# Layer 1's inverse norms from layer 0's finished rows, brought to the partition groups through DRAM

**Trace summary.** The page is one execution under the profiler, slowest core; times in us unless marked ns, Lnnn a source line. Parts: engine busy times, 40 slices in busy tenths (PEclk is TensorE's granted clock), DMA queues, the critical chain, the costliest instruction groups (busy, mean ns, idle before and its releaser), DMA issues.

```text
span 938.2 us, 16037 instructions; the slowest of 8 cores (936.7 to 938.2 us)
## 1 busy us (share of the span) xinstructions
PE 918.3 (98%) x4579; PEld 436.4 (47%) x4670; DVE 588.3 (63%) x992; ACT 426.5 (45%) x1103; POOL 430.5 (46%) x376
## 2 busy tenths in 40 slices
PE   7999999999999999999999999999999999999997
PEld 4554444444444444444444444444444444444443
DVE  3575787968778786886845455463545644555435
ACT  4263554363463535445264354544545355353312
POOL 6333435553443454435546463543535535355342
PEclk9999999999999999999999999999999999999999
DMA  8998353395244143425969434144243333431142
GB/s 174 184 199 226 112 147 129 100 166 180 68 154 116 69 135 112 158 68 120 228 157 191 137 113 135 70 134 112 97 129 111 119 86 119 108 136 45 57 147 112
DMA packets 61878, 120.98 MB, mean 129 GB/s; under 512 B 6608, under 2 KB 35536, under 8 KB 61792
## 3 DMA queue, kind: packets, MB, share of 16 engines
q1 hardware_dynamic: 52880, 103.04, 35.9%
q0 software_dynamic: 8912, 16.91, 12.2%
HBM read 103.28 MB, written 33.55 MB: 146 GB/s over the span
## 4 chain that ended last, share of the span: by engine, by line
PE 93%; DVE 2%; issue 2%; DMA 1%; ACT 1%; POOL 0%; DVEq 0%; POOLq 0%; ACTq 0%
PE psG L444 56%; PE psO L588 21%; PE psG L545 12%; PE psG L558 2%; PE psG L588 1%; DMA Win<-win 1%; DVE tmpw L799 1%; ACT xs L624 1%; DMA ring<-x 1%; POOL small L956 0%; PE psG L522 0%; DVE hT L733 0%; ACT tmpo L699 0%; PE psG L567 0%; PE psG L488 0%
## 5 line engine op out<-in xcount | busy, mean ns | idle before, releaser
L444 PE MATMUL psG<-hT,Win 128*128 128x512 bf16 (+1 forms) x2533 | 564.9, 376 | 4.4 <-DMA Win<-win 0.9
L444 PEld LDWEIGHTS psG<-hT,Win 128*128 128x128 bf16 x2592 | 250.6, 98 | 284.9 <-issue 3.8
L992 POOL TENSOR_TENSOR ring<-ring,tmpo 128x1024 f32<-128x1024 f32 x60 | 147.9, 2465 | 83.7 <-DVE tmpo L921 83.6
L699 ACT ACTIVATE tmpo<-psO 128x1024 f32<-128x1024 f32 x60 | 61.3, 1021 | 123.1 <-PE psO L588 123.0
L588 PE MATMUL psO<-Wout,yT 128*128 128x512 bf16 x504 | 115.1, 379 | 0.4
L986 POOL TENSOR_TENSOR small<-small 128x1 f32<-128x1 f32 x64 | 42.8, 668 | 156.9 <-DVE small L897 154.0
L545 PE MATMUL psG<-Wv,hT 128*128 128x512 bf16 x504 | 112.5, 379 | 0.6 <-DVE tmpa L852 0.2
L624 ACT ACTIVATE xs<-ring,small 128x256 bf16<-128x256 f32 x224 | 93.5, 498 | 26.1 <-POOL small L956 26.1
L588 PE MATMUL psO<-Win,yT 128*128 128x512 bf16 x450 | 103.8, 379 | 0.7
L672 ACT ACTIVATE vbuf<-psG,small 128x512 bf16<-128x512 f32 x64 | 46.3, 773 | 119.3 <-DVE small L837 119.3
L981 POOL TENSOR_TENSOR yT<-tmpa,tmps 128x512 bf16<-128x512 f32 x64 | 80.6, 1270 | 32.8 <-DVE tmps L843 32.4
(11 more groups left out here) (87 smaller groups left out, 780.7 us busy)
## 6 DMA issues: line engine op xcount, KB each, us to landing
ring<-x SPq DMA_DIRECT2D x72, 512.0 KB, 5.9
ring<-x SPq DMA_DIRECT2D x224, 128.0 KB, 3.9
x<-ring SPq DMA_DIRECT2D x32, 512.0 KB, 3.1
out<-ring SPq DMA_DIRECT2D x31, 512.0 KB, 2.8
Win<-win POOLq DMA_DIRECT2D x8, 512.0 KB, 14.0
Win<-winz POOLq DMA_DIRECT2D x8, 512.0 KB, 14.5
Wout<-wout POOLq DMA_DIRECT2D x4, 512.0 KB, 24.3
Wv<-winv POOLq DMA_DIRECT2D x4, 512.0 KB, 16.0
```

Source lines behind the costliest of these rows:

```text
L444: i = e.matmul(out=dst, lhsT=Win[:, slot, dk, :], rhs=rhs[:, dk, :], start=(dk == 0), stop=(dk == 7))
L699: e.activation(out=tmpo[nOut[s] % 2][:, :], in_=pso(k, j), func=AF.Square, scale=RD, accum_out=c_pss(k, j)).then_inc(a_po, 1)
L992: e.tensor_tensor(out=x_in[:, :], in0=x_in[:, :], in1=tmpo[n % 2][:, :], op=ALU.add).then_inc(g_add, 1)
```

**Old kernel.**

| | before |
|---|---|
| time, median of 3 executions | 942.69 us (lowest 941.58) |
| span of the profiled execution, slowest core | 938.2 us |
| TensorE matmul (PE) busy | 918.3 us, 98% |
| TensorE weight load (PEld) busy | 436.4 us, 47% |
| VectorE (DVE) busy | 588.3 us, 63% |
| ScalarE (ACT) busy | 426.5 us, 45% |
| GpSimd (POOL) busy | 430.5 us, 46% |
| share of PE in the chain that ended last | 93% |

**Task.**

```python
def rmsnorm(x, g):
    y = x * lax.rsqrt(jnp.mean(x * x, axis=-1, keepdims=True) + EPS)
    return y * g

for i in range(2):
    h = rmsnorm(x, pre_norm[i])
    # layer 0: h @ w_in -> gated width-3 convolution and causal pooling, @ w_out
    # layer 1: h @ w_in -> u, v, z; v layer-normed and mixed in chunks of 128, u * v * silu(z), @ w_out
    m = even_layer(h, ...) if i == 0 else odd_layer(h, ...)
    x = x + rmsnorm(m, post_norm[i])
```

**Change tried.** Layer 1 no longer has the steps sq, ssum and var. In their place layer 0 has a step sqn for each of its four row groups u of a block: once the residual add has finished the rows in the ring, ScalarE squares the 128 x 1024 tile into tmpo and sums each row into one column. After the fourth, GpSimd adds the epsilon and takes the power -0.5 (rn), and SyncE stores the 128 x 4 result in a DRAM tensor rn (rst). A block of layer 1 loads it in four DMAs into the 128 x 16 columns that pre reads (rld), so that each of the four partitions of a row has the value. The rows wait in the ring for their sqn before they are replaced, and xs is now counted by pre in place of sq.

```diff
         last = n == NB
         def nxt(*kinds):
-            return [] if last else [(kind, n, i) for kind, i in kinds]
+            return [] if last else [(kind, n, i) for kind, i in kinds
+                                    if n < NT or kind not in ("sq", "ssum", "var")]
+
+        def own(u, q=p):
+            return [("sqn", q, u)] if 0 <= q < NT else []
         def prv(*kinds):
             return [] if p < 0 else [(kind, p, i) for kind, i in kinds]
-        head = []
+        head, first = [], []
         if k >= 2:
             head += [("st", k - 2, 3)]
+            if k - 2 < NT:
+                first = [("sqn", k - 2, 3), ("rn", k - 2, 0), ("rst", k - 2, 0)]
+        if NT <= n < NB:
+            head += [("rld", n, 0)]
         head += nxt(("ldp", 2), ("ldp", 3))
         mid1 = prv(("st", 0), ("ldr", 2))
         mid2 = prv(("st", 1), ("ldr", 3))
...
         elif layer_of(k) == 0:
             st += head
-            st += [("A", k, 0)] + nxt(("sq", 0), ("sq", 1))
+            st += [("A", k, 0)] + first + nxt(("sq", 0), ("sq", 1))
             st += [("B", k, 0)] + prv(("out", 0)) + nxt(("ssum", 0), ("var", 0)) + prv(("pvar", 0)) + [("conv", k, 0)]
             st += prv(("pst", 0)) + mid1
-            st += [("A", k, 1)] + nxt(("pre", 0), ("pre", 1)) + [("conv", k, 1)]
+            st += [("A", k, 1)] + own(0) + nxt(("pre", 0), ("pre", 1)) + [("conv", k, 1)]
             st += prv(("out", 1), ("pvar", 1)) + nxt(("sq", 2)) + prv(("pst", 1)) + mid2
             if k == 2:
                 st += [("mask", 2, 0)]
             if k == NT - 1:
                 st += [("wuz", k, h) for h in range(3)]
             st += [("B", k, 1)] + nxt(("sq", 3), ("tr", 0))
-            st += [("A", k, 2)] + nxt(("ssum", 1), ("var", 1), ("tr", 1))
+            st += [("A", k, 2)] + own(1) + nxt(("ssum", 1), ("var", 1), ("tr", 1))
             st += prv(("out", 2), ("pvar", 2)) + [("conv", k, 2)] + [("setup1", 2, 0), ("setup2", 2, 0)] * (k == 2)
             st += prv(("pst", 2)) + mid3 + nxt(("pre", 2), ("pre", 3)) + [("B", k, 2)]
             if k == NT - 1:
                 st += [("wuz", k, h) for h in range(3, 6)]
-            st += [("A", k, 3)] + nxt(("tr", 2), ("tr", 3), ("gm", 0))
+            st += [("A", k, 3)] + own(2) + nxt(("tr", 2), ("tr", 3), ("gm", 0))
             st += prv(("out", 3), ("pvar", 3)) + [("conv", k, 3)] + prv(("pst", 3)) + [("B", k, 3)]
             if k == 2:
                 st += [("wv", 2, 0)]
...
         else:
             st += head
-            st += [("V", k, 0), ("vn", k, 0)] + nxt(("sq", 0))
-            st += [("V", k, 1), ("vn", k, 1)] + nxt(("sq", 1))
+            st += [("V", k, 0), ("vn", k, 0)] + first
+            st += [("V", k, 1), ("vn", k, 1)]
             st += [("out", p, 0), ("pvar", p, 0), ("pst", p, 0)] + mid1 + [("V", k, 2), ("vn", k, 2)]
-            st += [("V", k, 3), ("vn", k, 3)] + nxt(("ssum", 0), ("var", 0)) + [("out", p, 1), ("pvar", p, 1)]
+            st += [("V", k, 3), ("vn", k, 3)] + [("out", p, 1), ("pvar", p, 1)]
             st += [("H", k, 0), ("pst", p, 1)] + mid2 + [("S", k, 0), ("yh", k, 0)] + nxt(("pre", 0))
             st += [("S", k, 1), ("H", k, 1), ("yh", k, 1)] + nxt(("pre", 1))
-            st += [("S", k, 2), ("H", k, 2), ("yh", k, 2)] + nxt(("tr", 0), ("sq", 2))
-            st += [("out", p, 2), ("pvar", p, 2)] + nxt(("tr", 1), ("sq", 3)) + [("pst", p, 2)] + mid3
+            st += [("S", k, 2), ("H", k, 2), ("yh", k, 2)] + nxt(("tr", 0))
+            st += [("out", p, 2), ("pvar", p, 2)] + nxt(("tr", 1)) + [("pst", p, 2)] + mid3
             st += [("ldr", k, 2), ("ldr", k, 3)] * last
-            st += [("S", k, 3), ("H", k, 3), ("yh", k, 3)] + nxt(("ssum", 1), ("var", 1))
+            st += [("S", k, 3), ("H", k, 3), ("yh", k, 3)]
             st += [("S", k, 4), ("H", k, 4), ("yh", k, 4)] + nxt(("pre", 2))
             st += [("S", k, 5), ("H", k, 5), ("yh", k, 5)] + nxt(("pre", 3), ("tr", 2))
             st += ([("out", p, 3), ("pvar", p, 3)] + nxt(("tr", 3), ("gm", 0)) + [("pst", p, 3)]) * (not last)
...
+    rn_d = dt("rn", [NT, 128, 4], F32, kind="Internal").ap()
...
+        c_nss = lambda k, u: small[:, 354 + par(k) * 8 + u:355 + par(k) * 8 + u]
+        c_nr = lambda k: small[:, 358 + par(k) * 8:362 + par(k) * 8]
-        nSq, nVar, nPre, nTr, nA, nB, nV, nH, nS, nOut, nSt = [
-            _numbered((kind,)) for kind in ("sq", "var", "pre", "tr", "A", "B", "V", "H", "S", "out", "st")]
+        nSq, nVar, nPre, nTr, nA, nB, nV, nH, nS, nOut, nSt, nSqn, nRn = [
+            _numbered((kind,)) for kind in ("sq", "var", "pre", "tr", "A", "B", "V", "H", "S", "out", "st", "sqn", "rn")]
-        nXs = nSq
+        nXs = nPre
...
                         e.wait_ge(d_xs, nPre["pre", k, u])
                 else:
                     e.wait_ge(*stored["st", k, u])
+                    if k < NT:
+                        e.wait_ge(a_sqn, nSqn["sqn", k, u])
 
             for s in ORDER:
                 kind, k, u = s
+                if kind == "rst":
+                    e.wait_ge(g_rn, nRn["rn", k, 0])
+                    e.dma_start(out=rn_d[k, :, :], in_=c_nr(k)).then_inc(s_rst[par(k)], 16)
+                if kind == "rld":
+                    e.wait_ge(s_rst[par(k)], 16 * ((k - NT) // 2 + 1))
+                    if k >= NT + 2:
+                        e.wait_ge(a_xs, nPre["pre", k - 2, 3])
+                    for a in range(4):
+                        e.dma_start(out=c_r(k, 0, 16)[32 * a:32 * a + 32, :].rearrange("j (g u) -> j g u", g=4),
+                                    in_=rn_d[k - NT, :, :].rearrange("(g j) u -> j g u", j=32)
+                                    ).then_inc(s_rld[par(k)], 16)
                 if kind in ("ldp", "ldr"):
                     ti = max(k, 0) % NT
                     rows = HAL if k < 0 else 128
...
                     rows = HAL if k < 0 else 128
                     e.wait_ge(*loaded("ldp", k, j))
 
-                    q = next((q for q in nXs if nXs[q] == nXs[s] - 4), None)
+                    q = next((q for q in nXs if nXs[q] == nXs["pre", k, j] - 4), None)
                     if q is not None and q[1] < NPE:
                         e.wait_ge(p_tr, nTr["tr", q[1], q[2]])
                     elif q is not None:
                         e.wait_ge(d_tr, nTr["tr", q[1], q[2]] - 4 * NPE - 1)
                     if k >= NPE:
                         for g in range(4):
-                            i = e.activation(out=xs[(nXs[s] - 1) % 4][:, g * 256:(g + 1) * 256],
+                            i = e.activation(out=xs[(nXs["pre", k, j] - 1) % 4][:, g * 256:(g + 1) * 256],
                                              in_=row("ldp", k, j)[:, g * 256:(g + 1) * 256], func=AF.Square,
                                              scale=RD, accum_out=c_ss(k, 4 * j + g, 4 * j + g + 1))
                         i.then_inc(a_sq, 1)
                         continue
-                    e.activation(out=xs[(nXs[s] - 1) % 4][0:rows, :], in_=row("ldp", k, j)[0:rows, :], func=AF.Square,
+                    e.activation(out=xs[(nXs["pre", k, j] - 1) % 4][0:rows, :], in_=row("ldp", k, j)[0:rows, :], func=AF.Square,
                                  scale=RD, accum_out=c_ss(k, j, j + 1)[0:rows, :]).then_inc(a_sq, 1)
+                elif kind == "sqn":
+                    n = nOut["out", k, j]
+                    e.wait_ge(g_add, n)
+                    if k >= 2:
+                        e.wait_ge(g_rn, nRn["rn", k - 2, 0])
+                    e.activation(out=tmpo[n % 2][:, :], in_=row("ldr", k, j)[:, :], func=AF.Square, scale=RD,
+                                 accum_out=c_nss(k, j)).then_inc(a_sqn, 1)
                 elif kind == "pre":
                     rows = HAL if k < 0 else 128
-                    e.wait_ge(g_r, nVar[var_of(k, j)])
-                    xi = xs[(nXs["sq", k, j] - 1) % 4]
+                    xi = xs[(nXs["pre", k, j] - 1) % 4]
+                    if k < NT:
+                        e.wait_ge(g_r, nVar[var_of(k, j)])
+                    else:
+                        e.wait_ge(*loaded("ldp", k, j))
+                        e.wait_ge(s_rld[par(k)], 64 * ((k - NT) // 2 + 1))
+                        q = next(q for q in nXs if nXs[q] == nXs[s] - 4)
+                        e.wait_ge(d_tr, nTr["tr", q[1], q[2]] - 4 * NPE - 1)
                     if k >= NPE:
                         for g in range(4):
+                            c = 4 * j + g if k < NT else 4 * g + j
                             i = e.activation(out=xi.rearrange("p (c g i) -> p c g i", c=8, g=4)[:, :, g, :],
                                              in_=row("ldp", k, j)[:, g * 256:(g + 1) * 256].rearrange(
                                                  "p (c i) -> p c i", c=8),
-                                             func=AF.Copy, scale=c_r(k, 4 * j + g, 4 * j + g + 1))
+                                             func=AF.Copy, scale=c_r(k, c, c + 1))
```

(33 more changed lines are left out.)

**Estimate beforehand.** The prediction took TensorE to bound both layers and summed 942.7 us, less 4.0 for the group sums, plus 0.3 for the new squares' delays, to 939.0 us, between 936.5 and 943 in 8 cases of 10.

**Effect.** Run time stayed within half a per cent, up by 0.29%.

| | before | after |
|---|---|---|
| time, median of 11 executions each | 942.58 us | 944.42 us |
| ratio of the two kernels' times | | 1.0029, 95% interval 1.0021 to 1.0038 |
| span of the profiled execution, slowest core (its time) | 938.2 us (not given) | 942.0 us (943.52 us) |
| spans of the 8 cores | 936.7 to 938.2 us | 939.7 to 942.0 us |
| ScalarE busy | 426.5 us | 408.6 us |

The kernel became 0.3% slower, though the squares, the group sums and the powers of layer 1 are gone.

The account below looks back on a forecast made before the run.

Parts of the forecast that it names:

- TensorE bounds both layers: Both layers: TensorE busy 426.4 of 430 us and 397.7 of 400 us, so only its work or waits move the end.
- Relief of ScalarE and GpSimd is worth nothing by itself: Layer 1: removing squares (some 77 us of ScalarE), epsilon adds and powers gains nothing, as TensorE hardly waits for them.
- The 16 group sums give back 0.25 us each, 4.0 us: Layer 1: removing each sum's two float32 weight loads and short matmuls on TensorE saves 0.25 us, 16 times.
- ScalarE's new squares delay it by less than a bank turn, 0.3 us in all: Layer 0: 32 squares of about 1.2 us cause delays smaller than a bank turn's slack, counted as 0.3 us.
- The way to the other side, ScalarE's queue held by the wait for GpSimd: Layer 0, 7 blocks: late psG release costs 28 us, giving 967 us; slower by over 2% had chance 0.02.
- The small norm transfers cost nothing: Transfers of the inverse norms run some blocks ahead of their use and cost nothing.

**Why the prediction was wrong.**

The kernel became 0.3% slower where 0.4% faster was forecast. The main cause: the new squares and the new inverse norm stand in ScalarE's and GpSimd's queues ahead of work that TensorE needs soon. With every part of the change kept and the places of its steps moved, the kernel took 939.69 us, ratio 0.9972 to the kernel before, where the change as made has 1.0029. In the change as made the new waits cost TensorE 5.0 us (4.5 of them gone with the other places), and 2.6 us came back where the group sums went.

- **TensorE bounds both layers.** Right: after the change it is busy 426.1 of 430 us in layer 0 and 400.0 of 400 in layer 1, at the full granted clock. But these two windows leave out the 30 us between them, from 470 to 500, in which layer 1 has already begun and half of the loss arose.
- **Relief of ScalarE and GpSimd is worth nothing by itself.** Right: ScalarE did 34 us less in layer 1, and with the removal alone (layer 1's squares, sums and powers left out, nothing in their place) the kernel gained only what its group sums had cost. The size of the relief was misread, with no effect on the sum: the quarters were priced at 0.6 us each, 77 us in all, but they start 0.40 us apart, since each accumulator read runs partly beside the next square, and the 128 took 54 us.
- **The 16 group sums give back 0.25 us each, 4.0 us.** The direction held, the size did not: this term was mis-sized. The lead over the kernel before grew by 0.27 us for each block of layer 1, 0.135 a sum, and with the removal alone TensorE's chain was 2.17 us shorter, ratio 0.9971. The forecast counted from one weight load's start to the next one's. The chain of waits in the same trace came nearer, with 0.12 us for the two small matmuls (start, length, what):

```profile
529.87 4.53 PE psG L545 x21
534.40 0.12 PE psG L522 x2
534.52 0.88 PE psO L588 x4
```

  The Trainium skill, page "TensorE: Matmul & The Clock Gate", section "Step-by-step: what each phase is for", says that weight loads are drawn ahead of running matmuls; by that rule, the trace agrees: the next load began at 534.27 us, while the last projection matmuls ran to 534.40.
- **ScalarE's new squares delay it by less than a bank turn, 0.3 us in all.** This step failed; a bank turn is the time until TensorE needs a half bank of psG again. The delay was read from one block in the middle of layer 0, and there it is true that it costs nothing: from block 3's first output square to block 6's, both kernels took 166.58 us. It was not read at blocks 1 to 3, where VectorE passed delays on to TensorE, nor at the switch. In blocks 1 to 3 the squares, by their own 1.05 us and by their wait for GpSimd's residual add, held the copies and output squares that VectorE needed: 2.4 us. When they stood behind the input squares and scalings, and in block 1 also behind the output square, that stretch was back at 151.83 us (before 151.77, as changed 154.15).
- **What the prediction did not name: GpSimd's queue.** At the switch of layers the inverse norm, which waits for a ScalarE square, stood between the first and second layer norm's powers. That delayed three norms. With the square, the inverse norm and its store behind the fourth norm, the stretch took 19.34 us in place of 21.56 (before 18.99): 2.2 of the 2.6 us lost there. The other 0.3 us are a gap that was there with the removal alone as well. The Trainium skill, page "PSUM — Partial Sum Buffer", section "Engine vs sequencer instructions", calls the queues of ScalarE, VectorE and GpSimd strictly first in, first out. The trace agrees: the second norm's power had its input at 472.1 us and ran at 474.5, behind the inverse norm's.
- **The way to the other side, ScalarE's queue held by the wait for GpSimd.** The forecast named this as the way to a slower kernel and priced it at 28 us, as if every square of every block cost 1 us. The hold on the queue was real, but it cost 2.4 us, in three of the blocks, and reached TensorE through VectorE and little by psG: there TensorE waited 0.9 us for VectorE's hT (the transposed input), 0.7 for its scaling out of psO (the PSUM tile of the output projection) and 0.3 for its reading of psG.
- **The small norm transfers cost nothing.** They cost nothing measurable in the kernel as changed: squaring another tile, with rows and norm store holding nothing on SyncE, gave 944.31 us and the same waits. Whether they are harmless elsewhere is open. When the squares, the inverse norm and its store were only moved back, four of the eight cores had a gap of 1.1 to 4.2 us; on the worst, GpSimd's residual add waited 9.0 us for a row load. With block 6's last square in front of the first norm and the small loads of block 9 issued a block earlier, these gaps were gone; the two were not tried apart.

What stays open: the start-up before block 0's first square differed by over 3 us between cores of one execution and by 0.4 to 1.5 us between the medians of the changed kernels and of the one before, in kernels faster and slower than the one before; it does not explain the result, and its cause was not sought.

**What to carry to other kernels.**

Moving work to an engine with idle time is sure to be free only where it stands in that engine's queue behind everything that the bottleneck needs next, or where what it waits for is already done and the engine has nothing else to do. Check this at the first blocks and at every change of stage, not in a block from the steady middle. Price a removed operation on the bottleneck by what the chain of waits charges to it (0.12 us here, measured 0.135), not by the distance between the starts of overlapped loads (0.25). And where a step has three parts (compute, post-process, transfer), place each in its own engine's gap: here the square went ahead of the first norm and the power behind the fourth.

**What the runs showed of the hardware.**

A 2 KB norm load in 16-byte pieces landed 2.7 us after its issue in layer 1 (median of 20 on one core), but 12.9 us after it at the switch (median of the four there, same core), where layer 1's weights are loaded and the DMA engines are 90% busy or more most of the time. A 512 KB row store issued 11 to 15 us ahead of these small loads landed after 19.2 to 21.8 us on the cores of the kernel before, 19.8 to 27.1 us in the kernel after, and 18.9 to 23.0 us once the small loads had been taken out of this stretch. With the norm store inside the stretch as well, in the kernel that held nothing on SyncE, it took 21.4 to 34.2 us. In the kernel after this store was also issued later, at 452 to 456 us against 448 to 450 before and 449 to 453 with the small loads gone, and so closer to the weight loads, which may account for part of it. These are sightings in single executions; the mechanism was not measured by itself.
